# A third of the modulation columns moved to TensorE, between the steps of the recurrence and of attention

## The chip, the cores and the metric

The kernel runs on one core of a Trainium2 chip (trn2). The metric is the device time of one execution in microseconds, lower is better. Each core has TensorE (PE, matmuls into PSUM), VectorE (DVE), ScalarE (ACT), GpSimd (POOL) and SyncE (SP), each with its own queue of instructions, and 16 DMA engines that all queues share.

## The reference

Two blocks of a network on 256 tokens of width 2048, float32, one after the other. Each makes six modulation vectors of 2048 numbers (shift, scale and gate of the mixer and of the feed-forward part) from a condition vector:

```
mod = silu(c) @ w_ada + b_ada                    # 2048 x 12288, one row of c
sh_m, sc_m, gt_m, sh_f, sc_f, gt_f = split(mod, 6)
h = rmsnorm(x) * (1 + sc_m) + sh_m
x = x + gt_m * rmsnorm(mixer(h @ w_in) @ w_out)  # mixer: HGRN2 and gated delta recurrences
h = rmsnorm(x) * (1 + sc_f) + sh_f
x = x + gt_f * rmsnorm(relu(h @ w_ff1)**2 @ w_ff2)
# second block: the same modulation from ada_w_2, a mixer of several attentions, a SwiGLU
```

Each of the two modulation matrices is 100 MB, read once and multiplied with one vector. A chunk is 512 of its 12288 columns (4 MB); there are 24 for each block, four for each of the six vectors.

## The kernel before

Activations lie transposed (features on partitions, 256 tokens along the row): `xT` the residual, `hT` (h_t in the profile) the normalised input, `big` ("wide") the rest. The dense products run in `phase_split_product`. Their weights come through `core.ring`, two slots of 1 MB (a group: 4 row tiles of 128 x 512), that SyncE refills in the order of `core.streams`; a slot is free when `core.used` has counted the group. ScalarE makes the high half of weights and inputs (L643), VectorE the low half (L682), and PE multiplies high by high (L737), high by low (L743) and low by high (L744): 12 matmuls for a row tile of 512 columns. `in_1`, `ff_1` take eight turns of two column chunks (32 row tiles), `ff_2` four turns of one chunk of 64 row tiles (its 256 are counted here as eight times 32). Accumulators are eight banks of PSUM, one tile each.

The modulation is computed by VectorE (`Ada`): for each row tile of a chunk one `scalar_tensor_tensor` multiplies 128 x 512 weights by a number per partition and adds to a running sum (L353), 16 for a chunk. PE then sums over the partitions with a column of ones (L367), ScalarE copies the row and stores it in DRAM (`store_rows`, L375, L379), and `phase_modulation` reads it back, transposes it on PE (L433) and adds the bias (L439) to have it as columns. The chunks have a ring of their own, four slots of 0.5 MB, filled by GpSimd's queue. Before the first norm eight chunks run alone (16 slots, filled by SyncE); 16 run in `in_1`, 16 of the second block in `ff_1`, 8 in `ff_2`: two a turn, that is two for 32 row tiles in `in_1` and `ff_1`, and two for 64 in `ff_2`. VectorE's steps are spread between its low halves.

`phase_hgrn` computes the first recurrence over eight levels. For each VectorE makes differences of the decays (L993, L997) and the scaled operands (L1005, L1006, `prod_ready`), ScalarE an exponential, PE 16 matmuls (L916 at level 0, eight; L925 from then on), and VectorE takes the result in (L1011); the differences of level l wait for the matmuls of level l-2. `phase_compress` makes the compressed keys of one attention, a chain of short steps over all engines. `phase_attention` goes through 11 packs of up to four score maps: PE computes the scores of pack n+1 (L1895), then waits for the probabilities of pack n (`p_ready`, from L2037 of VectorE), transposes them (L1909) and multiplies with V (L1932). These three phases have no weights to load but the small ones of compress; six or seven PSUM banks are in use, bank 7 is not.

## Time and profile before

| | us |
|---|---|
| median of 3 runs | 3521.26 (3518.54 to 3524.17) |
| profiled execution, first to last instruction | 3524.8 |
| PE busy | 2946.7 (84%) |
| DVE busy | 2124.7 (60%) |
| ACT busy | 1490.4 (42%) |
| modulation before the first norm | to 129.6 |
| `in_1` | 143 to 643 |
| HGRN, gated delta | 647 to 948 |
| `out_1`, norms | 948 to 1088 |
| `ff_1`, `ff_2` | 1088 to 1560, 1560 to 1960 |
| `in_2` | 2018 to 2314 |
| compress, attention | 2316 to 2372, 2372 to 2600 |
| `out_2`, SwiGLU, `down`, last norm, output | 2607 to 3525 |

Times inside the execution are counted from its first instruction. "Granted clock" is the share of full speed that TensorE was given: 1.0 is 2.4 GHz, 0.5 is 1.2 GHz. A busy PE is one with a matmul in flight, PEld one with a weight load in flight. A wait is idle time of an engine put down to what ended it.

### The profile page before, as it was taken

What the parts mean: (1) busy time and instruction counts of PE and PEld (TensorE: products, weight loads), DVE (VectorE), ACT (ScalarE), POOL (GpSimd) and SP (SyncE); (2) the same over time, 40 slices, a digit from 0 to 9 for tenths busy, and PEclk for the clock granted to TensorE, in tenths of its full rate; (3) what the DMA queues carried; (4) which work ended last, traced back from release to release, by engine and by line L of the source; (5) the groups of instructions that cost most, each with busy time, mean ns of one, the idle gap of its engine ahead of it and who ended that gap; (6) DMA issues with size and microseconds to landing.
All of it is one profiled execution on the core that took longest, in us unless ns stands there. A gap on an engine that the chain in (4) does not pass through costs nothing. (4 is left out here: it accounts for less than half of the span.)

```text
span 3524.8 us, 59094 instructions
## 1 busy us (share of the span) xinstructions
PE 2946.7 (84%) x21792; PEld 2773.4 (79%) x21792; DVE 2124.7 (60%) x3101; ACT 1490.4 (42%) x2499; POOL 328.2 (9%) x438
## 2 busy tenths in 40 slices
PE   2388888648796898989999599976578999999998
PEld 1388787446796888888999499974368999999997
DVE  6766666675437677767787477643345444444664
ACT  1233333334433444445545366633244444444554
POOL 1111111610001121111111000000000000000000
PEclk6699999877998999999999799975579999999999
DMA  9598989200145888877777355410023555555553
GB/s 344 192 266 282 262 265 278 70 0 1 46 146 195 281 290 288 302 252 247 266 251 261 69 163 166 159 59 0 0 82 122 191 181 186 181 179 167 185 175 119
DMA packets 293792, 631.77 MB, mean 179 GB/s; under 512 B 23946, under 2 KB 45070, under 8 KB 293414
## 3 DMA queue, kind: packets, MB, share of 16 engines
q1 hardware_dynamic: 236096, 459.68, 40.5%
q0 software_dynamic: 46080, 167.79, 13.6%
q10 hardware_dynamic: 11494, 2.64, 0.5%
q8 instruction: 79, 1.29, 0.1%
q14 instruction: 43, 0.35, 0.0%
HBM read 627.87 MB, written 2.20 MB: 179 GB/s over the span
## 5 line engine op out<-in xcount | busy, mean ns | idle before, releaser
L743 PE MATMUL accumulators<-h_parts,weight_parts 128*128 128x256 f32 x5696 | 1466.9, 289 | 21.5 <-DVE weight_parts L682 21.3
L744 PE MATMUL accumulators<-h_parts,weight_parts 128*128 128x256 f32 x5696 | 1455.2, 287 | 0.0
L682 DVE TENSOR_TENSOR weight_parts<-weights,weight_parts 128x512 fp32r<-128x512 f32 (+1 forms) x968 | 898.9, 937 | 600.3 <-ACT weight_parts L643 599.0
L743 PEld LDWEIGHTS accumulators<-h_parts,weight_parts 128*128 128x128 f32 x5696 | 1116.0, 196 | 38.2 <-DVE weight_parts L682 37.4
L643 ACT ACTIVATE weight_parts<-weights 128x512 fp32r<-128x512 f32 (+1 forms) x968 | 765.5, 825 | 886.4 <-DMA weights<-in_w_in 301.7
L744 PEld LDWEIGHTS accumulators<-h_parts,weight_parts 128*128 128x128 f32 x5696 | 1116.5, 196 | 0.0
L737 PE MATMUL accumulators<-h_parts,weight_parts 128*128 128x256 f32 x5696 | 948.4, 290 | 182.4 <-ACT weight_parts L643 148.8
L737 PEld LDWEIGHTS accumulators<-h_parts,weight_parts 128*128 128x128 f32 x5696 | 806.7, 197 | 209.8 <-ACT weight_parts L643 121.9
L353 DVE SCALAR_TENSOR_TENSOR ada_sums<-ada_weights,c_act,ada_sums 128x512 f32<-128x512 f32 x672 | 485.8, 744 | 0.0
L642 ACT ACTIVATE h_parts<-wide 128x512 fp32r<-128x512 f32 x216 | 135.5, 627 | 308.7 <-DMA weights<-in_w_ff 174.9
L680 DVE TENSOR_TENSOR h_parts<-wide,h_parts 128x512 fp32r<-128x512 f32 x216 | 148.7, 689 | 173.2 <-ACT weight_parts L643 172.7
L306 POOL DMA_DIRECT2D ada_weights<-in_ada_w x192 | 138.8, 723 | 1068.9 <-DVE ada_sums L353 525.5
L1524 PE MATMUL accumulators<-in_h_parts,in_weight_parts 128*128 128x256 f32 x1632 | 204.7, 286 | 30.4 <-DVE in_weight_parts L1616 30.4
L1524 PEld LDWEIGHTS accumulators<-in_h_parts,in_weight_parts 128*128 128x128 f32 x1632 | 202.0, 193 | 31.5 <-issue 30.0
L1614 DVE TENSOR_TENSOR in_h_parts<-h_t,in_h_parts 128x256 fp32r<-128x256 f32 x224 | 95.4, 426 | 100.4 <-ACT in_weight_parts L1552 99.8
L306 POOL DMA_DIRECT2D ada_weights<-in_w_ada x128 | 92.7, 724 | 511.7 <-DVE ada_sums L353 289.8
L1551 ACT ACTIVATE in_h_parts<-h_t 128x256 fp32r<-128x256 f32 x224 | 93.1, 416 | 108.7 <-PE accumulators L1524 73.5
L1616 DVE TENSOR_TENSOR in_weight_parts<-weights,in_weight_parts 128x448 fp32r<-128x448 f32 (+6 forms) x224 | 133.8, 597 | 0.0
L1552 ACT ACTIVATE in_weight_parts<-weights 128x448 fp32r<-128x448 f32 (+6 forms) x224 | 121.5, 542 | 0.0
L367 PE MATMUL accumulators<-ada_sums,ones 128*1 128x256 f32 x192 | 51.8, 414 | 69.8 <-DVE ada_sums L358 69.8
L459 PE MATMUL accumulators<-wide,ones 128*128 128x256 f32 x224 | 64.5, 459 | 42.1 <-ACT wide L450 42.1
L1524 PE MATMUL accumulators<-in_weight_parts,in_h_parts 128*128 128x256 f32 (+3 forms) x576 | 94.6, 314 | 3.1 <-DVE in_weight_parts L1616 3.1
(316 smaller groups left out, 1920.0 us busy)
## 6 DMA issues: line engine op xcount, KB each, us to landing
weights<-in_w_ff SPq DMA_DIRECT2D x128, 1024.0 KB, 7.0
ada_weights<-in_ada_w POOLq DMA_DIRECT2D x192, 512.0 KB, 6.0
weights<-in_w_in SPq DMA_DIRECT2D x80, 1024.0 KB, 9.6
ada_weights<-in_w_ada POOLq DMA_DIRECT2D x128, 512.0 KB, 7.8
weights<-in_ffn_w_gate SPq DMA_DIRECT2D x44, 1024.0 KB, 5.0
weights<-in_ffn_w_up SPq DMA_DIRECT2D x44, 1024.0 KB, 5.0
weights<-in_ffn_w_down SPq DMA_DIRECT2D x44, 1024.0 KB, 5.1
ada_weights<-in_w_ada SPq DMA_DIRECT2D x64, 512.0 KB, 8.0
```

Of the source, the lines that this page charges most:

```text
L306: queue.dma_start(self.ring[:, q % self.slots], self.w[:, q % AGROUPS, :, bass.ds(chunk * CW, CW)]).then_inc(self.landed[q % self.slots], 16)
L353: ins = nc.vector.scalar_tensor_tensor(out=acc, in0=w, scalar=number, in1=acc, op0=ALU.mult, op1=ALU.add)
L642: nc.scalar.activation(x[:, held:held + take, 0, :], core.big[:, kt:kt + take, :], ACT.Copy)
L643: nc.scalar.activation(w[:, held:held + take, 0, :], core.ring[:, q % RING, k:k + take, :], ACT.Copy).then_inc(core.high_ready, take)
L680: nc.vector.tensor_tensor(x[:, held:held + take, 1, :], core.big[:, kt:kt + take, :], x[:, held:held + take, 0, :].bitcast(F32), ALU.subtract)
L682: ins = nc.vector.tensor_tensor(w[:, held:held + take, 1, :], core.ring[:, q % RING, k:k + take, :], w[:, held:held + take, 0, :].bitcast( ...
L737: nc.tensor.matmul(accs[nt], w[:, held, 0, cols[nt]], xk[:, 0, :], start=(kt == 0), stop=False)
L743: nc.tensor.matmul(accs[nt], w[:, held, 0, cols[nt]], xk[:, 1, :], start=False, stop=False)
L744: ins = nc.tensor.matmul(accs[nt], w[:, held, 1, cols[nt]], xk[:, 0, :], start=False, stop=(kt == KG * per_chunk - 1))
L1524: ins = nc.tensor.matmul(out, stationary[:, a], moving[:, b], start=(kt == 0 and n == 0), stop=(kt == KT - 1 and n == 2))
L1552: nc.scalar.activation(w[:, k, 0, 0:width], core.ring[:, g % RING, k, 0:width], ACT.Copy).then_inc(core.high_ready, 1)
L1616: ins = nc.vector.tensor_tensor(w[:, k, 1, 0:width], core.ring[:, (st.first + 4 * c + kg) % RING, k, 0:width], w[:, k, 0, 0:width].bitcast ...
```

## The change

The 48 chunks are divided anew. Eight still run alone at the start. `in_1` and `ff_1` take one chunk a turn (8 each), `ff_2` two a turn as before, now one of each block. The remaining 16 chunks become two streams of the weight ring: `ada_mid` (4 chunks, 16 groups of 1 MB) in HGRN and `ada_late` (12 chunks, 48 groups) in compress and attention. There PE multiplies them itself, in `ada_group`: the weight tile is the stationary operand and one column of silu(c) the moving one, 16 f32 matmuls for a group, so the sums come out as columns in bank 7. VectorE's partial sums are now summed over partitions in the same form (four matmuls with one column of ones), and the row store, the DRAM trip and `phase_modulation` are gone: one addition of the bias stays (`add_bias`). To make bank 7 free, dense products put two tiles in one bank and hand over and wait for tiles in pairs. `ff_1` keeps its modulation ring in `hT` and so has room for eight row tiles of weight halves instead of four; its first loads wait until `hT` has been read. The DMA of the next product's first weights (`out_1`, `out_2`) is issued behind the new streams.

```diff
+def ada_column(which, chunk):
+    return NMOD * which + NT * chunk
+def add_bias(nc, core, which, chunk, chunks):
+    at, n = NT * chunk, NT * chunks
+    bias = (C_BADA, C_BADA2)[which] + at
+    sums = ada_column(which, chunk)
+    return nc.vector.tensor_tensor(core.mod[:, which, at:at + n], core.ps[:, ADA_BANK, sums:sums + n],
+                                   core.cols[:, bias:bias + n], ALU.add)
...
     def other_loads(self, queue):
-        n = ATURN * AGROUPS
-        with queue.Fori(0, self.turns - 1) as i:
-            for q in range(self.slots, n):
-                self.load_when_free(queue, i, q)
-            for q in range(self.slots):
-                self.load_when_free(queue, i + 1, q)
-        for q in range(self.slots, n):
-            self.load_when_free(queue, self.turns - 1, q)
+        n = self.per_turn * AGROUPS
+        for load in range(self.slots, self.turns * n):
...
+            self.load_when_free(queue, load // n, load % n)
...
+    def sum_partitions(self, pe, i):
         nc, core = self.nc, self.core
-        for c in range(ATURN):
-            pe.wait_ge(core.ada_sums_ready, i * ATURN + (self.before * ATURN + c + 1))
-            for h in range(2):
-                ins = nc.tensor.matmul(core.ps[0:1, bank0 + 2 * c + h, SEQ:2 * SEQ], core.ones[:, 0:1],
-                                       self.acc[:, c, 0, h * SEQ:(h + 1) * SEQ], start=True, stop=True)
-            ins.then_inc(core.ada_rows_ready, 1)
-    def store_rows(self, act, i, bank0):
-        nc, core = self.nc, self.core
-        act.wait_ge(core.ada_rows_ready, i * ATURN + (self.before * ATURN + ATURN + 1))
-        act.wait_ge(core.ada_stored, i * 16 + (self.before * 16 + 1))
-        nc.scalar.activation(self.row.rearrange("p c (h n) -> p (c h) n", h=2),
-                             core.ps[0:1, bank0:bank0 + 2 * ATURN, SEQ:2 * SEQ], ACT.Copy
-                             ).then_inc(core.ada_rows_taken, 1)
-        act.wait_ge(core.ada_rows_taken, i + (self.before + 1))
-        act.dma_start(core.mod_dram[self.which:self.which + 1, bass.ds((i * ATURN + self.chunk0) * CW, ATURN * CW)],
-                      self.row.rearrange("p c n -> p (c n)")).then_inc(core.ada_stored, 16)
+        for c, (_, which, chunk0, stride) in enumerate(self.parts):
+            pe.wait_ge(core.ada_sums_ready, i * self.per_turn + (self.chunks0 + c + 1))
+            for j in range(NT):
+                column = i * (NT * stride) + (ada_column(which, chunk0) + j)
+                ins = nc.tensor.matmul(core.ps[:, ADA_BANK, bass.ds(column, 1)], self.acc[:, c, 0, j * P:(j + 1) * P],
+                                       core.ones[:, 0:1], start=True, stop=True, skip_group_check=True)
+            ins.then_inc(core.ada_sums_taken, 1)
+    def add_biases(self, dve):
+        dve.wait_ge(self.core.ada_sums_taken, self.chunks0 + self.turns * self.per_turn + 1)
+        if self.per_turn > 1 and self.parts[0][1] == self.parts[1][1]:
+            add_bias(self.nc, self.core, self.parts[0][1], self.parts[0][2], self.turns * self.per_turn)
+        else:
+            for _, which, chunk0, _ in self.parts:
+                add_bias(self.nc, self.core, which, chunk0, self.turns)
+def ada_group(nc, core, pe, name, which, chunk0, n):
+    g = core.streams[name].first + n
+    kg, column = n % 4, ada_column(which, chunk0 + n // 4)
+    pe.wait_ge(core.landed[g % RING], 16 * (g // RING + 1))
+    for k in range(KG):
+        kt = KG * kg + k
+        for j in range(NT):
+            ins = nc.tensor.matmul(core.ps[:, ADA_BANK, column + j:column + j + 1],
+                                   core.ring[:, g % RING, k, j * P:(j + 1) * P],
+                                   core.c_act[:, KT * which + kt:KT * which + kt + 1],
+                                   start=(kt == 0 and j == 0), stop=(kt == KT - 1 and j == NT - 1),
+                                   skip_group_check=True)
+    ins.then_inc(core.used, 1)
...
+    depth = KG if ada and not wide and not ring else 2 * KG
...
+        def acc(c, nt):
+            return core.ps[:, 2 * c + nt // 2, (nt % 2) * SEQ:(nt % 2 + 1) * SEQ]
         def tile_done(eng, i, c, nt):
-            if nt < NT - 1:
-                eng.wait_ge(core.tile_ready, i * (3 * chunks) + (tr0 + 3 * c + nt + 1))
+            if nt < 2:
+                eng.wait_ge(core.tile_ready, i * chunks + (tr0 + c + 1))
...
-                    if ada and q < st.unit - 1:
-                        n, slots, at = ATURN * KT, KG * (st.unit - 1) // take, (KG * q + k) // take
+                    if ada and 0 < q < st.unit - 1:
+                        n, slots, at = ada.per_turn * KT, KG * (st.unit - 2) // take, (KG * (q - 1) + k) // take
...
-                            if kt == 0:
-                                if ada and c == 0 and nt == 0:
-                                    pe.wait_ge(core.ada_rows_taken, i + ada.before)
-                                pe.wait_ge(core.free[c], i * NT + (f0[c] + nt + 1))
-                            nc.tensor.matmul(accs[nt], w[:, held, 0, cols[nt]], xk[:, 0, :], start=(kt == 0), stop=False)
+                            if first and nt % 2 == 0:
+                                pe.wait_ge(core.free[c], i * NT + (f0[c] + nt + 2))
+                            nc.tensor.matmul(accs[nt], w[:, held, 0, cols[nt]], xk[:, 0, :],
+                                             start=(first and nt % 2 == 0), stop=False, skip_group_check=True)
...
+                if ring is not None:
+                    pool.wait_ge(core.x_low, 4 * x0 + 4)
...
+MID_CHUNK, LATE_CHUNK, LATE_CHUNKS = 16, 8, 12
...
+            load_rest(sp, core, core.streams["ada_mid"])
+            prefetch(sp, core, core.streams["out_1"])
...
                                            q_all[:, at:at + P], start=True, stop=True)
                 ins.then_inc(banks.filled, 1)
             for l in range(NL):
+                for n in range(2 * l, 2 * l + 2):
+                    ada_group(nc, core, pe, "ada_mid", 0, MID_CHUNK, n)
                 pe.wait_ge(prod_ready, l + 1)
                 if l == 0:
                     for n in range(2):
...
             v.link(dve, nc.vector.tensor_tensor(o, o, flat(HG, HH), ALU.mult))
+            dve.wait_ge(core.used, core.streams["out_1"].first)
+            add_bias(nc, core, 0, MID_CHUNK, 4)
...
-            prefetch(sp, core, core.streams["out_2"])
+            prefetch(sp, core, core.streams["ada_late"])
...
+            late = core.streams["ada_late"]
+            for g in range(RING, 4 + RING):
+                refill(sp, core, late, g // 4, g % 4)
...
                                                start=(l == 0), stop=(l == 31))
             ins.then_inc(s["hidden_ready"], 1)
+            ada_group(nc, core, pe, "ada_late", 1, LATE_CHUNK, 0)
             pe.wait_ge(s["gelu_ready"], 1)
...
             ins.then_inc(s["kv_ready"], 1)
+            ada_group(nc, core, pe, "ada_late", 1, LATE_CHUNK, 1)
             pe.wait_ge(s["f_cum"], 1)
...
                              ).then_inc(s["lam_wide"], 1)
+            ada_group(nc, core, pe, "ada_late", 1, LATE_CHUNK, 2)
             pe.wait_ge(s["kv_taken"], 1)
...
                                            kc[rows, :], start=True, stop=True)
             ins.then_inc(s["sc_ready"], 1)
+            ada_group(nc, core, pe, "ada_late", 1, LATE_CHUNK, 3)
             pe.wait_ge(s["p_ready"], 1)
...
+        def _(sp):
+            late = core.streams["ada_late"]
+            for g in range(4 + RING, late.groups):
+                refill(sp, core, late, g // 4, g % 4)
+            prefetch(sp, core, core.streams["out_2"])
...
             for n in range(N):
                 if n + 1 < N:
                     scores(n + 1)
+                for g in range(4 * n + 4, 4 * n + 8):
+                    ada_group(nc, core, pe, "ada_late", 1, LATE_CHUNK, g)
                 pe.wait_ge(p_ready, n + 1)
                 for m in range(len(packs[n][1])):
                     u = maps_before[n] + m
...
+                ("ada_mid", lambda i, q: mid[:, q, :, bass.ds((i + MID_CHUNK) * CW, CW)], 4, 4),
...
+                ("ada_late", lambda i, q: late[:, q, :, bass.ds((i + LATE_CHUNK) * CW, CW)], 4, LATE_CHUNKS),
...
-            ada = Ada(first, nc, core, w_ada, 0, 0, 4, FIRST_ASLOTS)
+            ada = Ada(first, nc, core, [(w_ada, 0, 0, 2), (w_ada, 0, 1, 2)], 4, FIRST_ASLOTS)
             phase_setup(nc, core, t, ada)
             phase_ada_first(nc, core, ada)
-        phase_modulation(nc, core, 0, 0, 8)
         phase_norm(nc, core, C_PREMIX, 0, 0, KT, summed=True)
-        phase_split_product(nc, core, "in_1", "out_1", on("act", into(core.big)), ada=(w_ada, 0, 8))
-        phase_modulation(nc, core, 0, 8, 16)
+        phase_split_product(nc, core, "in_1", "ada_mid", on("act", into(core.big)), ada=[(w_ada, 0, 8, 1)])
         with nc.sbuf_tensor("convolved", [P, 3 * HH, SEQ], F32) as conv:
             phase_hgrn(nc, core, conv)
             phase_gdn(nc, core, conv)
         phase_split_product(nc, core, "out_1", "ff_1", on("act", into(core.big[:, KT:2 * KT, :])))
         phase_residual_norm(nc, core, core.big[:, KT:2 * KT, :], C_POSTMIX, 2 * KT)
         phase_norm(nc, core, C_PREFFN, 0, 3 * KT, 4 * KT, summed=True)
-        phase_split_product(nc, core, "ff_1", "ff_2", on("act", square_relu), ada=(w_ada_2, 1, 0))
-        phase_split_product(nc, core, "ff_2", "in_2", [("act", ff2_tile)], ada=(w_ada_2, 1, 16))
-        phase_modulation(nc, core, 1, 0, 24)
+        ring = core.hT[:].rearrange("p a b -> p (a b)").rearrange("p (s k n) -> p s k n", s=ASLOTS, k=AK)
+        phase_split_product(nc, core, "ff_1", "ff_2", on("act", square_relu), ada=[(w_ada_2, 1, 0, 1)], ring=ring)
+        phase_split_product(nc, core, "ff_2", "in_2", [("act", ff2_tile)],
+                            ada=[(w_ada, 0, 20, 1), (w_ada_2, 1, 20, 1)])
         phase_residual_norm(nc, core, core.hT, C_POSTFFN, 5 * KT)
         phase_norm(nc, core, C_MIX2, 1, 0, KT, summed=True)
```

TensorE in HGRN, from the gate product on. The names: weights is the ring, c_act is silu(c), scaled the operands of a level. Before:

```order
L892 MATMUL accumulators<-h_t,w_gates 8x256 x32
L898 MATMUL accumulators<-ident,wide 128x128 x16
L906 MATMUL accumulators<-wide 128x128 x16
L916 MATMUL accumulators<-scaled 128x128 x8
L925 MATMUL accumulators<-scaled 128x128 x112
```

After:

```order
L895 MATMUL accumulators<-h_t,w_gates 8x256 x32
L901 MATMUL accumulators<-ident,wide 128x128 x16
L909 MATMUL accumulators<-wide 128x128 x16
L398 MATMUL accumulators<-c_act,weights 128x1 x32
L921 MATMUL accumulators<-scaled 128x128 x8
L398 MATMUL accumulators<-c_act,weights 128x1 x32
L930 MATMUL accumulators<-scaled 128x128 x16
```

Two groups of L398 now stand ahead of each level, eight times; the levels themselves are the same.

TensorE in compress and the first pack of attention. Before:

```order
L1725 MATMUL accumulators<-blocks,scores 64x15 x128
L1730 MATMUL accumulators<-cmp_hidden,cmp_w 128x15 x2
L1733 MATMUL accumulators<-cmp_w,cmp_hidden 15x64 x2
L1739 MATMUL accumulators<-ident,fox_rows 128x7 x2
L1745 MATMUL accumulators<-fox_rows,pick 128x256 x7
L1749 MATMUL accumulators<-lambda_parts,ones 128x1
L1758 MATMUL accumulators<-cmp_keys,wide 128x15 x16
L1764 MATMUL accumulators<-ident,cmp_scores 15x128 x16
L1701 UNCONDITIONAL_BRANCH
L1885 UNCONDITIONAL_BRANCH
L1895 MATMUL accumulators<-wide 128x256 x14
L1909 MATMUL accumulators<-ident,scores 128x128 x12
```

After, from the second of these rows to the first pack:

```order
L398 MATMUL accumulators<-c_act,weights 128x1 x16
L1744 MATMUL accumulators<-cmp_hidden,cmp_w 128x15 x2
L1747 MATMUL accumulators<-cmp_w,cmp_hidden 15x64 x2
L398 MATMUL accumulators<-c_act,weights 128x1 x16
...
L1764 MATMUL accumulators<-lambda_parts,ones 128x1
L398 MATMUL accumulators<-c_act,weights 128x1 x16
L1774 MATMUL accumulators<-cmp_keys,wide 128x15 x16
L398 MATMUL accumulators<-c_act,weights 128x1 x16
...
L1919 MATMUL accumulators<-wide 128x256 x14
L398 MATMUL accumulators<-c_act,weights 128x1 x64
L1935 MATMUL accumulators<-ident,scores 128x128 x12
```

In compress one group stands ahead of each of four waits, in attention four groups (64 matmuls) between the scores of pack n+1 and the transposes of pack n, eleven times.

## Rows read from the trace of the kernel before

**Rows 1.** Windows view, stretches of stages: length, busy time and instructions by engine.

```profile
core 0: us, PE busy (x) PEld busy (x) DVE busy (x) ACT busy (x) POOL busy (x), PEclk, DMA share, GB/s
143.00:643.00 500.00, 429.95 (x3136) 402.17 (x3136) 334.52 (x532) 168.91 (x328) 90.89 (x126) 0.94 0.90 268
1088.00:1560.00 472.00, 416.94 (x3137) 396.38 (x3138) 334.06 (x532) 199.11 (x397) 92.30 (x129) 0.95 0.83 285
1560.00:1960.00 400.00, 386.11 (x3104) 375.16 (x3103) 312.60 (x392) 201.66 (x273) 44.53 (x62) 0.99 0.73 251
2723.00:3233.00 510.00, 508.49 (x4224) 508.25 (x4224) 230.62 (x223) 222.94 (x243) 0.00 (x0) 1.00 0.54 181
...
648.00:662.00 14.00, 14.00 (x60) 5.57 (x59) 11.63 (x22) 7.25 (x5) 14.00 (x15) 0.90 0.00 1
682.00:766.00 84.00, 42.11 (x240) 40.67 (x240) 60.17 (x55) 12.66 (x8) 37.97 (x22) 0.70 0.00 0
2320.00:2342.00 22.00, 21.97 (x218) 21.87 (x217) 0.38 (x2) 0.00 (x0) 0.00 (x0) 0.50 0.00 1
...
2372.00:2597.00 225.00, 139.45 (x456) 95.82 (x456) 79.25 (x114) 70.93 (x232) 0.00 (x0) 0.58 0.00 0
```

**Rows 2.** Source view of L737 in `in_1`, `ff_1`, `ff_2`: ns min/median/max, first and last start.

```profile
L737 PE MATMUL accumulators<-h_parts,weight_parts x1024: 276/283/583, 143.3 to 641.8; 128*128 128x256 f32 x171
...
L737 PE MATMUL accumulators<-h_parts,weight_parts x1024: 276/283/583, 1088.2 to 1553.8; 128*128 128x256 f32 x171
...
L737 PE MATMUL accumulators<-h_parts,weight_parts x1024: 278/283/577, 1559.7 to 1957.6; 128*128 128x256 f32 x171
```

**Rows 3.** Waits view, `in_1` (140 to 645 us): total, times, longest.

```profile
ACT weight_parts L643 <- DMA weights<-in_w_in: 301.7, 56, 9.6
```

**Rows 4.** DMA view in `in_1` and `ff_2`: count, size, median us to landing.

```profile
weights<-in_w_in SPq DMA_DIRECT2D x62, 1024.0 KB, 10.1
...
weights<-in_w_ff SPq DMA_DIRECT2D x62, 1024.0 KB, 5.6
```

**Rows 5.** Timeline, 122 to 130 us: start, duration, engine, line, what.

```profile
122.41 1.87 PE L367 MATMUL accumulators<-ada_sums,ones 128*1 128x256 f32 x4 [8.93 <-DVE ada_sums L358]
...
129.60 0.18 DVE L504 SCALAR_TENSOR_TENSOR affine<-modulation,small_vectors 128x16 f32<-128x16 f32 x1 [0.55 <-PEq L418]
```

**Rows 6.** Timeline of TensorE in compress, 2341 to 2372 us, and loads from 2360.9.

```profile
2342.33 1.04 PE L1730 MATMUL accumulators<-cmp_hidden,cmp_w 64*128 64x15 f32 x4 [0.36 <-ACT cmp_hidden L1775]
...
2349.72 0.38 PE L1739 MATMUL accumulators<-ident,fox_rows 7*128 7x7 f32 x2 [5.82 <-DVE fox_rows L1822]
...
2357.29 6.18 PE L1758 MATMUL accumulators<-cmp_keys,wide 64*128 64x15 f32 x32
2367.55 3.59 PE L1764 MATMUL accumulators<-ident,cmp_scores 128*15 128x128 f32 x16 [4.08 <-DVE cmp_scores L1859]
...
2360.68 2.68 PEld L1758 LDWEIGHTS accumulators<-cmp_keys,wide 64*128 64x128 f32 x12
```

**Rows 7.** Timeline of TensorE in HGRN, and the source view of L925.

```profile
664.49 1.95 PE L906 MATMUL accumulators<-wide 128*128 128x128 f32 x16
...
682.49 3.78 PE L916 MATMUL accumulators<-scaled 128*128 128x128 f32 x16 [13.30 <-DVE scaled L1006]
...
745.71 5.77 PE L925 MATMUL accumulators<-scaled 128*128 128x128 f32 x32 [4.72 <-DVE scaled L1006]
...
L925 PE MATMUL accumulators<-scaled x224: 274/354/582, 694.3 to 765.0; 128*128 128x128 f32 x112
```

**Rows 8.** Timeline of TensorE, one pack of attention.

```profile
2438.40 7.19 PE L1895 MATMUL accumulators<-wide 64*128 64x256 f32 x16
2451.54 3.14 PE L1909 MATMUL accumulators<-ident,scores 128*128 128x128 f32 x12 [5.95 <-DVE scores L2037]
...
2463.06 3.35 PE L1895 MATMUL accumulators<-wide 64*128 64x256 f32 x7
```

**Rows 9.** Waits view of TensorE in attention, 2372 to 2597 us.

```profile
PE accumulators L1909 <- DVE scores L2037: 70.9, 10, 10.3
```

127 lines of the change are left out of this document (53 added, 74 removed).

## The prediction

> **What bounds the kernel now.** I read the windows view by stage first [rows 1]: which engine is full in a stage, at what granted clock, and what the DMA engines move. The product `gate_up` (2723 to 3233 us) has no modulation work beside it: PE is busy 508.5 of 510 us, 4224 matmuls. A row tile is 12 of them, so 1.449 us each and 46.4 us for 32. That is TensorE's floor for a dense product. `in_1` and `ff_1` don't reach it. Their 256 row tiles start over 498.5 us (143.3 to 641.8) and 465.6 us (1088.2 to 1553.8; `ff_2` begins at 1559.7, so the stage costs 471.5) [rows 2], that is 62.3 and 58.9 us for 32. `ff_2` takes 397.9 us for 256, 49.7 for 32. The waits say why [rows 3]: in `in_1` ScalarE waits 301.7 us for weights from DMA, and a 1 MB group lands after 10.1 us, where it takes 5.6 us in `ff_2` [rows 4]. The first two carry two modulation chunks (4 MB each) for 32 row tiles, `ff_2` one. They are bound by transfers, not by arithmetic.
>
> In HGRN and attention it is the other way round: no DMA (0.00) and PE with gaps, at a granted clock of 0.70 and 0.58 [rows 1]. The question is how long the new TensorE work takes, and how much of it fits in these gaps.
>
> **Dense products: the gain.** After the change `in_1` and `ff_1` carry one chunk for 32 row tiles, the ratio that `ff_2` has now. For `ff_1` I take `ff_2`'s rate: 8 x 49.7 + 2 us for a later first load (its ring lies in h_t, free only when the halves are formed) = 400 us against 471.5: -72 us. `in_1` moves the same bytes less well: share 0.90 at 268 GB/s where `ff_2` moves 251 at 0.73 [rows 1]. In DMA time a turn of `in_1` needs 0.90 x 62.3 = 56.1 us; a chunk of 4.2 MB at `ff_2`'s 251/0.73 = 344 GB/s is 12.2 us of it; 43.9 us remain. At a share of 0.87 (between the 0.83 and 0.90 that the bound stages reach) that is 50.5 us a turn, 404 for eight, and 5 for a longer first turn: 409 against 498.5, -89 us. Bounds of both: the floor of 46.4 gives -122 and -98; 54 and 51.5 us a turn (the two-slot ring still late) give -61 and -57. VectorE is no limit: 32 low halves and 16 steps a turn replace 32 and 32, and it was busy 334 of 500 us.
>
> **Sums as columns.** Row store, DRAM trip and transpose go. At the first one the last row sum ends at 124.3, and the norm starts at 129.6 [rows 5]. What is left between is one add and the end of the block, under 1 us: -4.5. The second and third lie behind the tail of a product and give less, some 3 and 2.5 us: -10 in all. The four one-column sums of a chunk take what the two 256-column ones took (on PE 1.87 us for a chunk at half clock [rows 5], against 8 records of 0.213). Two tiles share a bank now, so a tile is handed over one tile later: about 0.5 us at each of `ff_2`'s turn ends and 0.2 at the ends of the others, +3 us.
>
> Which clock? While L1725 ran from 2320 to 2342 the load path was busy 21.87 of 22 us, and the grant was 0.50 throughout. While L892 (eight weight columns, 256 moving) ran from 648 to 662, loads were busy only 5.57 of 14 us and the grant was 0.90 [rows 1]. L1758 too ran at half. The new groups are nearest to L1725 and L1758, so I take half clock where they run in a block.
>
> The Trainium skill ("TensorE: Matmul & The Clock Gate", "What's actually happening") says that a monitor sets the clock by how busy the PE has recently been, and its table of advice asks for a continuously busy TensorE. By that a block of new groups, which leaves no gap, would be granted 2.4 GHz; the row of L1725 speaks against it, and no row here shows 128x128 loads with one column. That outcome is the first rival.
>
> **Attention.** In each of 11 packs PE now does scores of n+1, then four groups, then waits for p_ready of n. One pack now [rows 8]: scores end at 2445.6, gap 5.95 us, transposes, P times V, next scores at 2463.06, period 24.66 us. The gaps before the transposes sum to 70.9 us [rows 9]. They hide that much and no more: 44 x 6.8 - 70.9 = +228 us. A pack goes to about 46 us. DMA hides: at half clock the first slot, freed at 6.8 us and refilled in 5.6 [rows 4], is there before 13.6. Behind PE, ScalarE's copies and exps wait for nothing new; VectorE will be early. Bounds: +34 (all at full clock, below) to +240 (the few stretches now at full clock lost).
>
> **Compress.** Four groups, between links of one chain [rows 6]. Behind L1725 nothing hides group 0 (gap 0.36): +6.4. Group 1 meets a gap of 5.82: +1.0. Group 2, ahead of L1758, meets none: +6.8. Group 3 meets 4.08: +2.7. Together +17 us; at full clock about +7.
>
> **HGRN.** Two groups stand before each of eight levels. The first pair falls into the 13.3 us before L916 [rows 7] and is hidden. From then on PE is the bound: a level's burst takes 5.8 us and the gap after it is 4.7, while a pair takes 7.2 to 13.6 us. The clock here is mixed (0.70), high just after a burst; 0.70 over 84 us means 34 us at full, some 4 a level, and I give 3.9 of them to each pair, so 3.9 + (64 - 35) x 0.213 = 10.1 a pair, and the first, behind the short L916, at half. From the end of L916 at 686.3: 13.6 + 5.9 + 6 x (10.1 + 5.9 + 0.3) = 117.3, so the levels end at 803.6 instead of 765.2: +38 us. Bounds +5 and +67. Its loads have 16 us for 2 MB.
>
> **Sum.** -89 - 72 - 10 + 3 + 38 + 17 + 228 = +115 us. On the profiled execution's 3524.8 us that is 3640; the median of the runs lies 3.5 us lower (3521.3), so 3636 us.
>
> **Rivals.** First, the other side: the new blocks are granted full clock, and keep it for the scores and P times V around them. In a pack two groups are resident (7.2 us); the third waits for a slot freed at 3.6 and landing 5.6 us later, so four take some 16.2; the rest of a pack shrinks from 18.7 to about 11.5 us (an estimate: scores and P times V halve, the transposes wait for ScalarE as now). 27.7 against 24.66, +34 for 11 packs. With HGRN +5 and compress +7: -122, 3399 us. If only the groups are fast, the pack is 18.7 + 16.2, +113, 3478 us. The kernel is faster once a group in attention takes under (6.8 - 115/44) = 4.2 us. For it: the engine has no gap in a block. Against: L1725. One in ten, at 3440.
>
> Second, half clock, and the dense products go to the floor: 59 us less, 3577 us. For it: DMA engines were at 0.73 in `ff_2`, with room. Against: `ff_2` has that room now and doesn't reach the floor.
>
> Third, half clock, and the two-slot ring keeps the products slow: -61 and -57, 43 us more, 3679 us. For it: a refill is issued only when a group is used up, and `in_1` reads worst.
>
> **How the numbers follow.** Forecast 0.50, second rival 0.18, third 0.18, first 0.10, and 0.04 for a mixed clock in attention that lands near or below the time before. The range leaves out the first rival and the mixed clock, and reaches from 3562 (second rival, HGRN at +24) to 3700 (third, attention at +240, HGRN at +47). A measurement of this kernel can tell about 0.2% (7 us) from no change. Faster 0.12, same 0.02, slower 0.86.
>
> **What would show it.** Granted clock near 0.50 in attention and 0.213 us from one load of L398 to the next; about 300 us of L398 in that stage, pack periods near 46 us, waits of L1935 for VectorE gone. `in_1` near 409 and `ff_1` near 400 us, with 1 MB landing in 6 to 7 us. Wrong if the new lines run at 0.11 us, if f32 matmuls with one column show one record each, or if a turn of `in_1` stays above 55 us.

## The result, and the profile after

The changed kernel takes 3602.07 us (median of 4 runs, 3590.95 to 3608.73) against 3519.9 us for the kernel before in the same comparison: 1.0244 times as long, with a 95% interval of 1.0219 to 1.0269 (the ratios here are those of the record, over the runs; the two medians alone give 1.0233). It is slower, as forecast (3636 us, range 3562 to 3700), by 34 us less than the forecast. The profiled execution spans 3597.5 us, against 3524.8 before: +72.7, where +115 was forecast. The steps below are measured on these two.

The windows view of the kernel after, by stage (`in_1`, `ff_1`, `ff_2`, attention), answers to [rows 1]. Columns as there.

```profile
core 0: us, PE busy (x) PEld busy (x) DVE busy (x) ACT busy (x) POOL busy (x), PEclk, DMA share, GB/s
139.00:556.00 417.00, 396.33 (x3126) 386.22 (x3127) 252.22 (x396) 165.21 (x316) 44.30 (x62) 0.98 0.90 241
1037.00:1421.00 384.00, 377.51 (x3135) 376.65 (x3134) 238.43 (x268) 173.43 (x259) 47.30 (x66) 1.00 0.76 262
1422.00:1823.00 401.00, 386.53 (x3123) 380.79 (x3123) 312.93 (x394) 196.53 (x265) 44.41 (x62) 0.98 0.74 251
...
2249.00:2675.30 426.30, 406.16 (x1869) 365.02 (x1869) 82.13 (x118) 79.48 (x240) 0.00 (x0) 0.57 0.33 109
```

The same view of the kernel before, for its attention, from the first scores to the first tile of `out_2`:

```profile
2372.00:2606.70 234.70, 141.47 (x461) 96.53 (x461) 82.02 (x117) 78.58 (x240) 0.00 (x0) 0.59 0.00 0
```

Attention went from 234.7 to 426.3 us. It got no faster clock for its new work: 0.57, as 0.59 before, although TensorE is now busy 95% of the time.

The source view of the dense products' first matmul (L737 before, L727 after) answers to [rows 2]. Five rows, in the order `in_1`, `out_1`, `ff_1`, `ff_2`, `out_2`: first and last start.

```profile
L727 PE MATMUL accumulators<-h_parts,weight_parts x1024: 276/283/577, 138.8 to 556.1; 128*128 128x256 f32 x171
...
L727 PE MATMUL accumulators<-h_parts,weight_parts x256: 283/283/577, 899.2 to 992.1; 128*128 128x256 f32 x128
...
L727 PE MATMUL accumulators<-h_parts,weight_parts x1024: 279/283/574, 1036.4 to 1415.7; 128*128 128x256 f32 x171
...
L727 PE MATMUL accumulators<-h_parts,weight_parts x1024: 278/283/416, 1421.4 to 1823.3; 128*128 128x256 f32 x171
...
L727 PE MATMUL accumulators<-h_parts,weight_parts x64: 278/283/577, 2675.3 to 2700.0; 128*128 128x256 f32 x64
```

Before, `out_1` began at 948.4 and `out_2` at 2606.7, where the window above ends. Subtracting starts gives the whole account:

| stretch | before | after | moved | forecast |
|---|---|---|---|---|
| start of `in_1` | 143.3 | 138.8 | -4.5 | -4.5 |
| `in_1`, first to last tile | 498.5 | 417.3 | -81.2 | -89 |
| last tile of `in_1` to `out_1` (HGRN in it) | 306.6 | 343.1 | +36.5 | +38 - 3 |
| `out_1` and norms, to `ff_1` | 139.8 | 137.2 | -2.6 | |
| `ff_1`, to `ff_2` | 471.5 | 385.0 | -86.5 | -72 |
| `ff_2`, first to last tile | 397.9 | 401.9 | +4.0 | |
| `ff_2` to `out_2`: `in_2`, compress, attention | 649.1 | 852.0 | +202.9 | +17 + 228 - 2.5 |
| `out_2` to the end | 918.1 | 922.2 | +4.1 | |
| sum, with +3 for the banks, which have no row | | | +72.7 | +115 |

Each of these is one execution, and a stage of the same code does not take the same time in all of them. Ten of the kernels in this document share the changed `in_1`, and in their profiles it takes 412.3 to 420.4 us; `ff_1` with the deeper buffers takes 383.3 to 388.4, and `ff_2` with two chunks a turn, over the same kernels, 397.3 to 410.5. A few microseconds between two profiles are within that.

A group of weights lands sooner than before the change, in `in_1` (10.1 us in [rows 4]) and in `ff_1` (DMA view: count, size, median us to landing; the third row is `ff_1` of the kernel before):

```profile
weights<-in_w_in SPq DMA_DIRECT2D x62, 1024.0 KB, 8.9
...
weights<-in_w_ff SPq DMA_DIRECT2D x64, 1024.0 KB, 6.0
...
weights<-in_w_ff SPq DMA_DIRECT2D x64, 1024.0 KB, 8.9
```

Compress (timeline of TensorE; the start of a piece, its length) answers to [rows 6]. Each of the four groups takes 6.99 us, and all the gaps are gone:

```profile
2202.12 6.99 PE L398 MATMUL accumulators<-c_act,weights 128*128 128x1 f32 x32
...
2210.53 6.99 PE L398 MATMUL accumulators<-c_act,weights 128*128 128x1 f32 x32
...
2225.01 6.99 PE L398 MATMUL accumulators<-c_act,weights 128*128 128x1 f32 x32
...
2238.03 6.99 PE L398 MATMUL accumulators<-c_act,weights 128*128 128x1 f32 x32
2244.88 3.27 PE L1781 MATMUL accumulators<-ident,cmp_scores 128*15 128x128 f32 x16
```

From the end of the long block ahead of it (L1738, 2202.2) to L1781 at 2244.9 it is 42.7 us. Before, from 2342.0 to 2367.6, it was 25.6. That is +17.1.

HGRN, the same view, two levels, answers to [rows 7]. From the second on, pairs take 8.7 to 13.7 us, and TensorE has no gap between them:

```profile
597.42 13.65 PE L398 MATMUL accumulators<-c_act,weights 128*128 128x1 f32 x64
610.93 6.30 PE L930 MATMUL accumulators<-scaled 128*128 128x128 f32 x32
...
682.73 9.01 PE L398 MATMUL accumulators<-c_act,weights 128*128 128x1 f32 x64
```

One pack of attention, answering to [rows 8]: scores, 4 groups in one block, transposes, the next pack's scores.

```profile
2324.41 7.19 PE L1919 MATMUL accumulators<-wide 64*128 64x256 f32 x16
2331.53 27.46 PE L398 MATMUL accumulators<-c_act,weights 128*128 128x1 f32 x128
2358.86 3.00 PE L1935 MATMUL accumulators<-ident,scores 128*128 128x128 f32 x12
...
2370.24 5.06 PE L1919 MATMUL accumulators<-wide 64*128 64x256 f32 x11
```

The period is 2370.24 - 2324.41 = 45.8 us, and the block of 27.46 us (0.2135 from one load to the next) is what is new. The same pack took 21.18 us before, from the row below to the 2438.40 of [rows 8], with its scores at full clock. The pack of 24.66 us in [rows 8] is the next one; it takes 42.2 after. All eleven average 38.8 us, where they averaged 21.3.

```profile
2417.22 3.72 PE L1895 MATMUL accumulators<-wide 64*128 64x256 f32 x16
```

L1935 no longer waits for VectorE. Now VectorE waits for TensorE (waits view in attention: total, times, longest):

```profile
DVE scores L2025 <- PE accumulators L1919: 271.5, 21, 34.9
```

### The profile page after: what moved, and what is told of

Same layout as the page of the kernel before. It is cut to its first block and busy times, and to the rows that moved or that the text cites. A ratio compares the mean times of both kernels' runs of the same rounds, so it can differ in the third digit from the quotient of the medians.

```text
span 3597.5 us, 61036 instructions
## 1 busy us (share of the span) xinstructions
PE 3256.0 (91%) x23901; PEld 3144.5 (87%) x23901; DVE 1939.2 (54%) x2705; ACT 1457.1 (41%) x2347; POOL 236.1 (7%) x310
## 5 line engine op out<-in xcount | busy, mean ns | idle before, releaser
L734 PE MATMUL accumulators<-h_parts,weight_parts 128*128 128x256 f32 x5696 | 1445.6, 286 | 13.7 <-DVE weight_parts L675 13.6
L736 PE MATMUL accumulators<-h_parts,weight_parts 128*128 128x256 f32 x5696 | 1440.1, 285 | 0.3 <-issue 0.3
L675 DVE TENSOR_TENSOR weight_parts<-weights,weight_parts 128x1024 fp32r<-128x1024 f32 (+1 forms) x840 | 876.4, 1058 | 606.4 <-ACT weight_parts L638 605.5
L734 PEld LDWEIGHTS accumulators<-h_parts,weight_parts 128*128 128x128 f32 x5696 | 1103.0, 194 | 23.1 <-DVE weight_parts L675 22.7
L736 PEld LDWEIGHTS accumulators<-h_parts,weight_parts 128*128 128x128 f32 x5696 | 1103.3, 194 | 0.5 <-issue 0.5
L638 ACT ACTIVATE weight_parts<-weights 128x1024 fp32r<-128x1024 f32 (+1 forms) x840 | 752.4, 922 | 708.1 <-PE accumulators L736 284.5
L727 PE MATMUL accumulators<-h_parts,weight_parts 128*128 128x256 f32 x5696 | 931.9, 286 | 95.9 <-DVE h_parts L664 61.0
L727 PEld LDWEIGHTS accumulators<-h_parts,weight_parts 128*128 128x128 f32 x5696 | 795.2, 194 | 106.5 <-issue 75.5
L398 PEld LDWEIGHTS accumulators<-c_act,weights 128*128 128x128 f32 x2048 | 389.8, 299 | 4.9 <-issue 4.8
L398 PE MATMUL accumulators<-c_act,weights 128*128 128x1 f32 x2048 | 390.7, 328 | 0.0
L362 DVE SCALAR_TENSOR_TENSOR ada_sums<-ada_weights,c_act,ada_sums 128x512 f32<-128x512 f32 x336 | 240.4, 744 | 0.0
L2025 DVE SCALAR_TENSOR_TENSOR scores<-distances,accumulators 128x512 f32<-128x512 f32 x33 | 21.8, 685 | 271.8 <-PE accumulators L1919 271.5
L1558 ACT ACTIVATE in_h_parts<-h_t 128x256 fp32r<-128x256 f32 x224 | 93.2, 416 | 105.5 <-PE accumulators L1531 72.7
L320 POOL DMA_DIRECT2D ada_weights<-in_w_ada x96 | 69.7, 726 | 659.2 <-DVE ada_sums L362 333.2
L1989 ACT ACTIVATE maps_t<-accumulators 128x384 f32<-128x384 f32 x40 | 19.7, 492 | 219.5 <-PE accumulators L1935 216.9
```

Source lines behind the costliest of these rows:

```text
L362: ins = nc.vector.scalar_tensor_tensor(out=acc, in0=w, scalar=number, in1=acc, op0=ALU.mult, op1=ALU.add)
L398: ins = nc.tensor.matmul(core.ps[:, ADA_BANK, column + j:column + j + 1], core.ring[:, g % RING, k, j * P:(j + 1) * P], core.c_act[:, KT * ...
L638: nc.scalar.activation(w[:, held:held + take, 0, :], core.ring[:, q % RING, k:k + take, :], ACT.Copy).then_inc(core.high_ready, take)
L675: ins = nc.vector.tensor_tensor(w[:, held:held + take, 1, :], core.ring[:, q % RING, k:k + take, :], w[:, held:held + take, 0, :].bitcast( ...
L727: nc.tensor.matmul(accs[nt], w[:, held, 0, cols[nt]], xk[:, 0, :], start=(first and nt % 2 == 0), stop=False, skip_group_check=True)
L734: nc.tensor.matmul(accs[nt], w[:, held, 0, cols[nt]], xk[:, 1, :], start=False, stop=False, skip_group_check=True)
```

## The experiments

All times are medians. The ratios are to the kernel before, run on the same chip. "After" is the changed kernel, 3602 us.

### Is the loss the weight loads of the late groups?

The first kernel leaves 15 of 16 matmuls out of each late group, the second 8 of 16. Transfers and waits are kept; the flag that ends a sum moves to the last matmul kept (not shown).

```diff
@@ ada_group
-    for k in range(KG):
+    kept = (1, 1) if which == 1 else (KG, NT)      # second kernel: (2, NT)
+    for k in range(kept[0]):
         kt = KG * kg + k
-        for j in range(NT):
+        for j in range(kept[1]):
```

> The changed kernel, but each of the 48 modulation groups in the compression and in the attention issues 1 of its 16 matmuls (the second block's column sums 8 to 19 are left out but for single terms). The transfers, the waits for them and the slots' release stay. My theory (the late part's price is the groups' weight loads on TensorE, 27.3 us in a row at half clock before each pack's weights): 45 of 48 parts of the late cost of 17 + 186 us go, and about 3602 - 200 = 3400 us is left, within 15. Rival (the late part costs by its transfers, or by the order in which SyncE and VectorE have to wait for it): the matmuls are not what waits, and the time stays over 3560.

> The changed kernel with 8 of the 16 matmuls of each late group (half of the terms of these sums are left out), all transfers and waits kept. My theory: a pack's block falls from some 25 us to some 13, of which 10.3 lie in the time in which TensorE waited for VectorE before the change; so 11 packs give back 12 to 13 us each and the compression 13: 3602 - 150 = 3450 us, within 15. If the loads' time were all added to the path, without any cover, half of (277 + 28) would go: also 3450; the two differ in late_1_of_16 alone, which would then be at 3316 rather than 3400. Rival (transfers and waits): over 3560.

With 1 of 16: 3411.7 us, 0.9673 (0.9643 to 0.9703), within the 15 us of the forecast. With the loads gone the loss is gone and turns into a gain of 3%. The transfers and waits alone cost less, but they do cost: attention takes 268.1 us, 33 more than before the change, and TensorE waits 76.6 us for `in_ada_w`, in 22 waits. The timeline of TensorE with 1 of 16, one pack, shows the third and the fourth group being waited for:

```profile
2312.88 1.01 PE L399 MATMUL accumulators<-c_act,weights 128*128 128x1 f32 x4
2318.91 0.59 PE L399 MATMUL accumulators<-c_act,weights 128*128 128x1 f32 x2 [5.02 <-DMA weights<-in_ada_w]
2321.55 0.59 PE L399 MATMUL accumulators<-c_act,weights 128*128 128x1 f32 x2 [2.06 <-DMA weights<-in_ada_w]
...
2340.51 1.01 PE L399 MATMUL accumulators<-c_act,weights 128*128 128x1 f32 x4
```

A pack takes 27.6 us rather than the 24.66 before, so a ring of two slots that carries 4 MB through a pack sets a floor of its own. With 8 of 16 it is 3476.9 us, 0.9888 (0.9857 to 0.9919), 12 us above the end of the range I gave and 27 above its middle. The reason is the same: when groups are short, the third one has not landed in time. These waits sum to 26.2 us, in 12 waits. The timeline of that kernel:

```profile
2321.47 4.39 PE L399 MATMUL accumulators<-c_act,weights 128*128 128x1 f32 x32
2328.58 6.99 PE L399 MATMUL accumulators<-c_act,weights 128*128 128x1 f32 x32 [2.72 <-DMA weights<-in_ada_w]
```

In the changed kernel no wait for `in_ada_w` is left in attention, since its blocks are long enough to hide the transfers, as the prediction said.

### Is HGRN's loss the same?

4 of 16 matmuls of each group in HGRN are kept (the same edit, with `kept = (1, NT) if which == 0`).

> The changed kernel with 4 of the 16 matmuls of each of the 16 modulation groups in HGRN (three quarters of the first block's column sums 16 to 19 are left out); transfers and waits kept. My theory: these blocks put 36.5 us on HGRN's path, nearly all of it weight loads; a pair of groups shrinks from 9 to 13 us to 2 to 3, so some 34 us of it go: 3568 us, within 8. Rival (the 16 transfers beside HGRN, or the release of out_1's first weights behind them, are the cost): within 8 us of 3602.

3566.6 us, 1.0115 (1.0078 to 1.0152): 35 us less than after, of 36.5 that the stage had grown. In the profiles the stage itself, from the last tile of `in_1` to `out_1`, falls from 343.1 to 306.3 us, where it was 306.6 before the change. The timeline of TensorE shows the gaps of [rows 7] back behind the short pairs:

```profile
611.07 1.84 PE L399 MATMUL accumulators<-c_act,weights 128*128 128x1 f32 x16
620.43 6.74 PE L931 MATMUL accumulators<-scaled 128*128 128x128 f32 x32 [7.51 <-DVE scaled L1012]
```

### What does the gain in the dense products come from?

One kernel keeps only the landing as columns and the pairing of banks (`ff_1`'s deeper buffers go back too). One puts the first block's eight chunks 16 to 23 back into `in_1`, four of them out of HGRN and four out of `ff_2`, and keeps the late groups. One takes only `ff_1`'s deeper buffers back. Core of the three edits, shortened:

```diff
--- columns_only
-  "in_1", "ada_mid", ..., ada=[(w_ada, 0, 8, 1)]
+  "in_1", "out_1", ..., ada=[(w_ada, 0, 8, 2), (w_ada, 0, 9, 2)]
-  "ff_1", ..., ada=[(w_ada_2, 1, 0, 1)], ring=ring
+  "ff_1", ..., ada=[(w_ada_2, 1, 0, 2), (w_ada_2, 1, 1, 2)]
-  "ff_2", ..., ada=[(w_ada, 0, 20, 1), (w_ada_2, 1, 20, 1)]
+  "ff_2", ..., ada=[(w_ada_2, 1, 16, 2), (w_ada_2, 1, 17, 2)]
-  every ada_group, its streams and its add_bias
--- mid_undone
   in_1 as above, ff_2 with (w_ada_2, 1, 20, 1) alone, no ada_group in HGRN
--- ff1_depth_4
-    depth = KG if ada and not wide and not ring else 2 * KG
+    depth = KG if ada and not wide else 2 * KG
```

> Only the landing of the sums and the pairing of the accumulators' banks are of the change: both thirds of the columns that TensorE sums in the changed kernel go back to VectorE, two chunks a turn in in_1, ff_1 and ff_2 as in the kernel before; no groups in HGRN, compression or attention. My prediction priced these parts at -10 (trips through DRAM) and +3 us (pairing): about 3515 us, -0.2%, within 10, with in_1 near 498 and ff_1 near 471. Rival: the pairing or the short form of the column sums (8 matmuls of a column each rather than 4 of a row, within the turn) costs or gives more than that, which would show as over 10 us either way in in_1, ff_1 and ff_2, and would then be part of what I put down to the fewer chunks.

3505.6 us, 0.9957 (0.9941 to 0.9973). The landing as columns is worth some 13 to 15 us rather than 7. The source view (L727, `in_1` and `ff_1`; the second row ends a few tiles early) and the landing in `ff_1`:

```profile
L727 PE MATMUL accumulators<-h_parts,weight_parts x1024: 276/283/583, 138.9 to 630.6; 128*128 128x256 f32 x171
...
L727 PE MATMUL accumulators<-h_parts,weight_parts x1023: 274/283/580, 1074.1 to 1530.0; 128*128 128x256 f32 x171
```

```profile
weights<-in_w_ff SPq DMA_DIRECT2D x64, 1024.0 KB, 8.6
```

`in_1` takes 491.7 us (498.5 before, 417.3 after), and `ff_1` has `ff_2` behind it at 1535.8, so 461.7 (471.5 before, 385.0 after). So some 7 and 10 us of what I put down to the fewer chunks come with the landing, and 74 and 77 us with the chunks. Each is read from one profile, and the 7 us are no more than `in_1`'s spread (`mid_undone` below has the same `in_1` at 483). From the last tile of `in_1` to `out_1` it is 2.9 us shorter than before, from that of `ff_2` to `out_2` 5.4 shorter, and from `out_2` to the end 1.7 longer. `ff_2` itself is 12 us longer in this profile, 409.6 us; the changed `ff_2` spreads from 397.3 to 410.5 from one execution to the next, so one profile can't say that the edit caused it.

> The changed kernel with one part undone: the first block's chunks 16 to 23 are again VectorE's in in_1 (two chunks a turn), none is summed in HGRN, and ff_2 has one chunk a turn left; the late groups stay. My theory of in_1 (its length goes by the chunks beside it): in_1 goes from 417 back to near 498, HGRN gives its 36 back, and ff_2 with half its chunks gains some 10 to 25: 3602 + 81 - 36 - 15 = 3632 us, within 15. Rival (in_1 got shorter because of the landing as columns and the paired banks, not of the fewer chunks): in_1 stays near 417, and the time is some 3602 - 36 - 15 = 3550 us.

3622.4 us, 1.0293 (1.0269 to 1.0316), within the range given. `in_1` spans 483 us again with the late groups and the columns as they are, which rules out the rival:

```profile
L727 PE MATMUL accumulators<-h_parts,weight_parts x1024: 276/283/583, 138.3 to 621.4; 128*128 128x256 f32 x171
```

So moving the eight chunks out of `in_1`, to HGRN and `ff_2`, is worth 20 us net by the medians, even in the dear form. The profiles are less sure of the size: the stages that the edit touches add up to some 7 us (`in_1` +66, HGRN -39, `ff_2` -20), and 15 of the 22 us between the two executions lie in attention, whose code is the same in both (see the point on attention below).

> The changed kernel with ff_1's buffers for the split operands 4 tiles deep, as before the change and as in in_1, in place of 8; the modulation ring stays in the memory that the change gave it. ff_1 got shorter by 86 us where I had predicted 72, with turns of 47 us, while in_1, with the same one chunk a turn, has turns of 50 to 53 us. Theory: the depth makes this difference; then ff_1's turns go to 50 to 53 us, and the time to 3602 + 8 x 4.5 = 3638 us, within 12. Rival (ff_1's product is just less hindered by its transfers than in_1's, whatever the depth): within 8 us of 3602.

3612.7 us, 1.0265 (1.0241 to 1.0289): between the two forecasts, and the medians' difference (11 us) is hardly more than the spread of the runs. The stage itself says a little more. `ff_1` starts at 1038.8, `ff_2` at 1432.0: 393.2 us against 385.0. Its row:

```profile
L727 PE MATMUL accumulators<-h_parts,weight_parts x1024: 276/283/574, 1038.8 to 1426.3; 128*128 128x256 f32 x171
```

Depth gives 5 to 10 us against the 383.3 to 388.4 of the kernels with deep buffers, not 36. The larger part of `ff_1`'s lead over `in_1` (turns of 47.0 after the first, against 50.4 to 53.2 us) is there at depth 4 too (47.2 to 48.9). What goes with it is the landing, 6.9 us there and 8.9 in `in_1`, with the same bytes beside it. Why `w_in` lands later than `w_ff` was not tried. In the reference the rows of `w_in` are 8208 numbers long and those of `w_ff1` 8192, so the two matrices lie differently in memory; no run says whether that is the reason.

### Can the clock be had, and by what?

At half clock the loads cost 0.21 us, at full half of that. Two kernels ask what brings the full clock. The first turns the operands of the late groups, so that 512 columns stream past one loaded column; the second keeps the 16 loads of 128x128 and streams 128 columns of ones past each instead of the one column. Both leave out the second block's sums 8 to 19: the first never turns its row into columns, the second writes where nobody reads. The edits are shortened.

```diff
@@ ada_group, late groups
--- late_rows_only
+   matmul(ps[0:1, ADA_BANK, 0:CW], c_act[:, KT + kt:KT + kt + 1], ring[:, g % RING, k, :],
+          start=(kt == 0), stop=(kt == KT - 1))
--- late_wide
-   matmul(ps[:, ADA_BANK, column + j:column + j + 1], ring[..., j * P:(j + 1) * P], c_act[:, one column])
+   matmul(ps[:, ADA_BANK, P:2 * P], ring[..., j * P:(j + 1) * P], ones[:])
```

> The changed kernel, but a late group turns its operands: the 128x1 column of the activated vector is the weights, and 512 columns of the modulation's weights stream past it, 4 matmuls a group in place of 16, into one row of PSUM (the row isn't turned into columns, so block two's sums 8 to 19 are left out). If the granted clock in attention stays at 0.50, a matmul of 512 float32 columns takes 4 x 512 / 1.2 GHz = 1.7 us, a group 6.8 us as now, and the time stays at 3602, within 20. The rival, which I think as likely as not: streamed columns, unlike few-column matmuls behind weight loads, bring the granted clock to 1.0; then a group takes 3.4 us, a pack's block 14 rather than 25 us, and attention's own matmuls take half their time as well: 3602 - 11 x (11 to 18) - 15 = 3390 to 3465 us.

> The changed kernel with each late group's 16 matmuls and their 16 weight loads of 128x128 float32 kept, but with 128 moving columns of ones in place of the one column of the activated vector, into a part of PSUM that nobody reads (block two's sums 8 to 19 are left out). It adds streamed columns and takes no load away. If what keeps the clock at 0.50 is that few columns stream (and late_rows_only was fast because it streams 512), the clock in the packs goes to 1.0, a matmul takes 4 x 128 / 2.4 GHz = 0.21 us and hides its loads, a group 3.4 us: near late_rows_only's 3442, within 20. If late_rows_only was fast because it has a quarter of the matmuls and loads of one column, the clock here stays at 0.50, a matmul takes 0.43 us, a group 6.8 us or more, and the time is 3600 us or over.

3442.1 us, 0.9772 (0.9755 to 0.979), and 3449.1 us, 0.9819 (0.9786 to 0.9851). Windows view over ten packs' time, first `late_rows_only`, then `late_wide`:

```profile
2240.00:2480.00 240.00, 211.25 (x707) 76.13 (x704) 78.52 (x113) 64.04 (x219) 0.00 (x0) 1.00 0.51 168
```

```profile
2240.00:2480.00 240.00, 211.80 (x1606) 189.76 (x1604) 69.32 (x98) 60.25 (x204) 0.00 (x0) 0.99 0.52 170
```

The granted clock is 1.00 and 0.99, where after has 0.57. TensorE is busy 88% of the stretch in both (95% after), and `late_wide` has as many loads as after and its load path busy 79% (86% after). So the loads' number is not the difference; the streamed columns that were added are. TensorE's busy share is not the difference either. `late_8_of_16`, with one column a load, was busy 88% of its packs too, and was granted 0.57:

```profile
2240.00:2500.00 260.00, 228.77 (x969) 191.16 (x969) 69.36 (x97) 61.56 (x203) 0.00 (x0) 0.57 0.45 150
```

`late_wide` also has other values in its moving operand; `late_rows_only` has the real ones and the same clock. The timeline of one pack of `late_wide`, two groups to a piece:

```profile
2339.45 7.41 PE L401 MATMUL accumulators<-ones,weights 128*128 128x128 f32 x64
2348.41 7.54 PE L401 MATMUL accumulators<-ones,weights 128*128 128x128 f32 x64 [1.54 <-DMA weights<-in_ada_w]
...
2360.50 1.51 PE L1959 MATMUL accumulators<-maps_t,wide 128*64 128x256 f32 x8
```

The same 64 loads that took 13.7 us now take 7.4, though 128 columns stream past each instead of one, and L1958's piece of eight (L1959 in this kernel), 2.8 us at half clock in after, takes 1.5. Doing more per load made everything around it faster.

### A version that beats both

`late_rows` completes the turned form: ScalarE copies each chunk's row from PSUM, TensorE turns it into 4 columns. `late_rows_2` moves the copy behind the small exponential of the dilated packs. `all_rows_2` does the same in HGRN too.

```diff
+def take_row(nc, core, act, c):
+    act.wait_ge(core.used, core.streams["ada_late"].first + 4 * (c + 1))
+    nc.scalar.activation(row_of(core, c), core.ps[0:1, ADA_BANK, 0:CW], ACT.Copy).then_inc(core.row_taken, 1)
+
+def turn_row(nc, core, pe, c):
+    pe.wait_ge(core.row_taken, c + 1)
+    for j in range(NT):
+        matmul(core.ps[:, 5, COLS_AT + NT * c + j:...], row_of(core, c)[:, j * P:(j + 1) * P], core.ones[0:1, 0:1])
@@ attention, TensorE
+                turn_row(nc, core, pe, n)
                 for g in range(4 * n + 4, 4 * n + 8):
@@ attention, ScalarE
                     exps(n + 1)
+                take_row(nc, core, act, n + 1)        # late_rows; in late_rows_2 below the next block
                 if packs[n][0] == "dil":
...
@@ all_rows_2, HGRN, ScalarE
                 nc.scalar.activation(X[:, l % 2, :], X[:, l % 2, :], ACT.Exp).then_inc(exp_ready, 1)
+                if l % 2 == 1:
+                    act.wait_ge(core.used, core.streams["ada_mid"].first + 2 * (l + 1))
+                    nc.scalar.activation(mid_row(core, l // 2), ps[0:1, ADA_BANK, 0:CW], ACT.Copy
+                                         ).then_inc(core.mid_taken, 1)
```

> The whole computation, with the late groups' operands turned as in late_rows_only (one 128x1 column as the weights, 512 columns of modulation weights streamed: 4 matmuls a group), and now completed: ScalarE copies each chunk's row out of PSUM after the pack's exponentials, and TensorE turns it into 4 columns by 4 matmuls of one row before the next chunk's groups. late_rows_only gave 3442 us with the clock at 1.00 in the attention. The completion adds 12 x 4 matmuls of a column (some 0.11 us a record, 1 us a chunk at full clock) and a copy of one partition on ScalarE, which has room: 3442 + 10 = 3452 us, within 12, 1.9% under the kernel before. Rival: the short matmuls and the waits for the copied row break the streaming, the clock falls back in part of the packs, and the time is 3480 to 3600 us.

3481.3 us, 0.9879 (0.9859 to 0.9898), the lower edge of the rival's range and not the 3452 of the forecast. The waits view of VectorE has the place:

```profile
DVE stats L2080 <- ACT stats L2018: 45.5, 3, 17.8
```

> late_rows with one move: in a dilated pack ScalarE copies the modulation row after its small exponential of the packs' maxima, not before it. In late_rows VectorE waited 45.5 us in three packs for that exponential (up to 17.8 us each), since ScalarE stood at the copy until the block of groups had ended; in late_rows_only these waits are 9.8 us. My theory: some 35 us come back, mostly on the path, with the clock at 1.00 through the packs: 3481 - 30 = 3450 us, within 12. Rival (the 40 us between late_rows and late_rows_only are the short matmuls of the turning and the clock that falls behind them): 3481, within 10.

3447.8 us, 0.9805 (0.9782 to 0.9828), as forecast. The same line of that kernel:

```profile
DVE stats L2080 <- ACT stats L2017: 9.8, 3, 3.9
```

A copy of 0.6 us, placed ahead of an exponential that VectorE waits for, had cost 33 us by the medians (taken on two chips; 26 by the two ratios). ScalarE stood at it until TensorE's block was over. In the profiles attention goes from 315.2 to 292.2 us, 23 us. Some 10 of them are idle time of TensorE, the other 13 are the same matmuls taking longer at a granted clock of 0.94 rather than 1.00. The rest of the difference between the two profiles lies ahead of attention, where the move changes nothing.

> late_rows_2 with the groups in HGRN turned in the same way: ScalarE copies a chunk's row after the exponential of every second level, TensorE turns all four rows at HGRN's end. HGRN's groups now cost 36 us (34 of them by their matmuls, as mid_4_of_16 showed). Theory: HGRN's pairs of groups, 8 x 3.4 us each 2, stream 8 x 512 columns in a row; at full clock a pair takes 7 rather than 9 to 13.6 us and HGRN's other matmuls go faster too: 15 to 30 us less than late_rows_2. Rival: the pairs stand between short bursts of HGRN's own, the clock stays at 0.50 there, a pair takes 13.7 us as before, and the waits for the copied row come on top: equal to late_rows_2 or up to 20 us over it.

3417.6 us, 0.9717 (0.9692 to 0.9741): 30 us under `late_rows_2`, the top of the range given, 2.8% under the kernel before and 5.1% under the changed one. In the profiles the stage with HGRN in it goes from 342.1 to 303.1 us, 39 us; before the change, without groups, it took 306.6. HGRN's levels in the windows view and in the timeline of TensorE:

```profile
590.00:672.00 82.00, 79.87 (x352) 37.73 (x352) 55.01 (x54) 14.43 (x12) 40.32 (x22) 0.96 0.55 180
```

```profile
605.38 7.03 PE L397 MATMUL accumulators<-weights,c_act 128*1 128x512 f32 x16
612.33 3.84 PE L962 MATMUL accumulators<-scaled 128*128 128x128 f32 x32
616.10 7.03 PE L397 MATMUL accumulators<-weights,c_act 128*1 128x512 f32 x16
```

A level with its two groups takes 10.7 us; before the change, at a clock of 0.70, a level took 10.5 without them. The full clock pays for the groups.

## Why the prediction was right, point by point

The forecast was right in direction, in mechanism and in range. On the profiles it is 42 us too high: 36 too many in attention and 14.5 too few gained in `ff_1`, against 8 too many gained in `in_1`; the other terms are within 5 us.

**The clock.** The forecast took half clock for the new blocks from the rows of L1725 and L1758. Right: in attention the grant was 0.57, and in this stretch of after, at a grant of 0.50 throughout (2296 to 2408 us), nearly every record of L398 lasts the same 0.352 us, and they start 0.2135 apart:

```profile
L398 PE MATMUL accumulators<-c_act,weights x351: 352/352/372, 2295.8 to 2404.5; 128*128 128x1 f32 x176
```

Eleven blocks sum to 276.8 us for 1408 loads, 0.197 each on average; at the 27.46 us of a block wholly at half clock they would take 302. The 25 us between are short stretches at full clock at the head of eight of the eleven blocks, 20 to 43 loads long, behind a burst of scores and P times V. The Trainium skill ("TensorE: Matmul & The Clock Gate", "What's actually happening") has the clock follow how busy the engine has been. By the engine's busy share, as this profile counts it, the traces do not bear that out: TensorE was busy 95% of attention at 0.57, and 88% at 0.99 in `late_wide`, which would be the other way round.

**Attention, +228.** Measured +191.6, 36 less; the term that was sized worst. The mechanism held: TensorE's idle time fell from 234.7 - 141.5 = 93.2 to 20.1 us, 73 hidden where I had 70.9. The forecast of 46 us for a pack came out only in the one pack that runs wholly at half clock and has that much work. The size failed in 44 x 6.8: 276.8 us of L398 rather than 299, because I let no block start at full clock. The windows' other difference, 406.2 - 141.5 = 264.7 us of new busy time, is 12 us under L398's own sum; records at the edges of blocks overlap, and some of attention's own matmuls fell into the full-clock stretches. The two can't be told apart here. How much of the stage gets the full clock also changes from one execution to the next. In `mid_4_of_16` (the row below) and `mid_undone`, whose attention code is the same, the stage took 441.7 us at a grant of 0.55, that is +207, 21 under the forecast; in `ff1_depth_4` it took 425.4. So of the 36 us, up to 15 are the luck of this profile, and the rest is the full clock that I gave to no block.

```profile
2213.60:2655.30 441.70, 421.61 (x1869) 378.21 (x1869) 82.15 (x118) 79.40 (x240) 0.00 (x0) 0.55 0.33 105
```

**Compress, +17.** Measured +17.1. The gaps of 5.82 and 4.08 us are filled, and the groups that had no gap are paid in full, as worked out.

**HGRN, +38.** Measured +36.5 for the stage with the tail of `in_1` (forecast +35 for both). The pair behind L921 took 13.65 us, forecast 13.6, and the six after it 10.3 on average, forecast 10.1. `mid_4_of_16` shows it is the matmuls.

**`in_1`, -89.** Measured -81.2, of which some 7 belong to the landing as columns. A turn took 52.1 us on average rather than 50.5, and the first one (52.2) was no longer than the rest, where I had added 5. The step that failed is the 12.2 us of DMA time that I let one chunk free in a turn. By the windows rows the DMA engines are still busy 0.90 of the time, so a turn needs 0.90 x 52.1 = 46.9 us of it and not 43.9: the chunk freed 9.2. The bytes that stayed kept moving badly, 241/0.90 = 268 GB/s at a full share, where I had taken the chunk out at `ff_2`'s 344. The share of 0.87 was wrong the other way and made up for part of this. The landing time of 8.9 us, where I expected 6 to 7, is a sign of the same.

**`ff_1`, -72.** Measured -86.5. The step that failed is "I take `ff_2`'s rate". `ff_2` has the same one chunk for 32 row tiles and takes 50 us for them, but `ff_1`'s turns, after a first one of 51.6, went to 47.0 us, next to the floor of 46.4. Some 10 us come with the landing as columns and 5 to 10 with the deeper buffers, which the diff showed and I left out of the sum. So the second rival (products at the floor) was half true: in `ff_1`, not in `in_1`.

**Columns, -10, and banks, +3.** `columns_only` gives 13 to 15 us in place of 7: the first two trips -4.5 and -2.9, as forecast, the one ahead of `in_2` about 5 instead of 2.5, the rest inside `in_1` and `ff_1`. No run takes the pairing of banks alone, so the +3 stayed untested. `ff_2` is 4.0 us longer after, which is within its spread. From `out_2` to the end it is 4.1 longer after, and 1.7 to 6.2 longer in the other eleven profiles of kernels with paired banks than in the one profile before; the pairing may be the cause, but that was not shown.

**The rivals.** The first one, full clock for the new blocks, did not happen in the changed kernel, but its mechanism is real: `late_wide` is the same loads at full clock, and its 3449 us lie between the two figures worked out for it (3399 if the work around speeds up too, 3478 if not). Both had HGRN at full clock too, at +5; `late_wide` leaves HGRN at half clock, and with +38 there they are 3432 and 3511, still on either side. Its condition was wrong: after has an engine without gaps, and it did not get the clock.

## What to carry to other kernels

Work that is moved to an idle TensorE is paid in weight loads when few columns stream past them, and it may then run at half clock for as long as it lasts; price it at that, against the gap it fills. If one operand is a vector, try the vector as the stationary side and stream the matrix: here the same sums cost 3.5 us a group instead of 6.8, and the granted clock rose for the neighbours too. Put the copy that follows such a block behind everything on its engine that someone else waits for.

## What the runs showed of the hardware that I had not expected

- More streamed work made a stage shorter. With 128 moving columns in place of 1 behind each 128x128 load, 64 loads took 7.41 us instead of 13.7, and the granted clock in attention went from 0.57 to 0.99.
- Turned operands: a piece of 512 float32 columns past one loaded column shows two records for each matmul. 8 such matmuls take 7.03 us at full clock, 0.88 us each, with the load path busy 76 of 240 us rather than 190.
- The 1 MB groups of `w_in` landed in 8.9 us and those of `w_ff` in 6.0, with one modulation chunk a turn beside each.
- A single copy of 0.6 us a pack in the wrong place on ScalarE made attention 23 us longer, some 13 of them through the clock.
- The same attention code took 425.4 to 441.7 us in four profiles of different kernels, with the granted clock between 0.57 and 0.55.
